# Stores of the mLSTM n moved behind the mixing, the layer norm constants loaded at the start, and the residual x loaded without a wait for stores

## The diff under test

- For the last chunk (c = 7) of an mLSTM head the new n is written to a buffer of its own, NPB, and no longer into SF. The 8 stores of n_p (128 elements of 4 bytes each) are issued after the loads of X1; before, two of them were issued at the end of each mLSTM head, behind its C.
- m_p and m_s are stored at the start of head 5, and no longer after the last head.
- LNGB has memory of its own and is loaded with the constants at the start, ahead of NSM.
- The loads of X1 wait for the last output (7, 7) and the last outer product (7, 15) on TensorE. Before, they waited for the last 4 stores of sample states, for the last C and n, for n_s, and for the last transposed chunk. The wait for the state stores moves to ScalarE's first normalisation, which writes X1T.

```diff
+    LNGB = AR.alloc([128, 4, 16], F32)
+    NPB = AR.alloc([128, 4, 2], F32)
...
-            e.scalar_tensor_tensor(SF[nxt][:, :, 256], old[:, :, 256], SD[:, c, h:h + 1], r[:, 256:258], ALU.mult, ALU.add).then_inc(PA.release("rows", hh, c), 1)
+            new = SF[nxt][:, :, 256] if c < 7 else NPB[:, h, :]
+            e.scalar_tensor_tensor(new, old[:, :, 256], SD[:, c, h:h + 1], r[:, 256:258], ALU.mult, ALU.add).then_inc(PA.release("rows", hh, c), 1)
...
-        e.wait_ge(*ln_in("ln"))
+        e.wait_ge(*const_sp("all"))
...
+                if bi == 0 and 0 in i:
+
+                    for j in range(NSLOT):
+                        e.wait_ge(*sst_out[(127 - j) % NSLOT]("sst", 7, 15 - j))
+                    e.wait_ge(*sf_out("sf", 7))
...
-        e.wait_ge(*small_out("ns"))
+        e.wait_ge(*small_out("ms"))
...
-        for out, in_ in ((SQ, c_sq), (RMASK, c_rmask)):
+        for out, in_ in ((SQ, c_sq), (RMASK, c_rmask), (LNGB, ln_d)):
...
-                    e.wait_ge(*(PA.emptied("st", hh, 7) if ret else PA.emptied("rows", hh, 7)))
-                    if ret:
-                        e.dma_start(out=dst, in_=SF[0][:, :, 0:256]).then_inc(sf_out.done("sf", hh), 16)
-                    else:
-                        e.dma_start(out=dst, in_=SF[0][:, :, 0:256]).then_inc(sf_out.done("sf0", hh), 16)
-                        e.dma_start(out=bass.AP(o_n_p.tensor, h * 256, [[1, 128], [1, 1]]), in_=SF[0][:, 0, 256:257]).then_inc(sf_out.done("sf1", hh), 16)
-                        e.dma_start(out=bass.AP(o_n_p.tensor, h * 256 + 128, [[1, 128], [1, 1]]), in_=SF[0][:, 1, 256:257]).then_inc(sf_out.done("sf", hh), 16)
+                    e.wait_ge(*PA.emptied("st", hh, 7))
+                    e.dma_start(out=dst, in_=SF[0][:, :, 0:256]).then_inc(sf_out.done("sf", hh), 16)
+                if hh == 5 and t == 0:
+                    e.wait_ge(*dve_step("mch", "own", 7))
+                    e.dma_start(out=o_m_p, in_=MCH[0:1, 8, :]).then_inc(small_out.done("mp"), 16)
+                    e.wait_ge(*dve_step("smt"))
+                    e.dma_start(out=o_m_s, in_=s_mt).then_inc(small_out.done("ms"), 16)
...
-        for i in range(NSLOT):
-            e.wait_ge(*sst_out[(127 - i) % NSLOT]("sst", 7, 15 - i))
-        e.wait_ge(*sf_out("sf", 7))
-        e.wait_ge(*small_out("ns"))
-        e.wait_ge(*PB.emptied("ytr", 7, 8))
-        e.dma_start(out=LNGB[:], in_=ln_d).then_inc(ln_in.done("ln"), 16)
+
+        e.wait_ge(*PO.filled("o", 7, 7))
+        e.wait_ge(*PA.filled("outer", 7, 15))
         for i in range(8):
             e.dma_start(out=X1[:, 2 * i:2 * i + 2, :], in_=xt_own[:, 2 * i:2 * i + 2, :]).then_inc(x1_in[i].done("x1", i), 16)
+        e.wait_ge(*dve_step("nnew", 7))
+        e.dma_start(out=o_n_s, in_=NSM[:]).then_inc(n_out.done("ns"), 16)
+        e.wait_ge(*PA.emptied("rows", 7, 7))
+        for h in range(4):
+            for j in range(2):
+                e.dma_start(out=bass.AP(o_n_p.tensor, h * 256 + j * 128, [[1, 128], [1, 1]]), in_=NPB[:, h, j:j + 1]).then_inc(n_out.done("np", h, j), 16)
```

More of the change, by code:

```diff
@@ L253, in build_once @@
     TMPF = [AR.alloc([128, 384], F32) for _ in range(5)]
-    LNGB = AR.alloc([128, 4, 16], F32)
     LNA = AR.alloc([128, 2, 16], F32)
@@ L273, in build_once @@
     x1_in = [Sig(nc, "x1_in%d" % i, tab, 16) for i in range(8)]
-    ln_in = Sig(nc, "ln_in", tab, 16)
+    n_out = Sig(nc, "n_out", tab, 16)
     pt_in = Sig(nc, "pt_in", tab, 16)
@@ L1541, in sp @@
+                    e.dma_start(out=dst, in_=SF[0][:, :, 0:256]).then_inc(sf_out.done("sf", hh), 16)
[4 more added lines that the diff above has]
+                    e.dma_start(out=o_m_s, in_=s_mt).then_inc(small_out.done("ms"), 16)
                 if g + NSLOT - 1 < 128:
                     load_state(g + NSLOT - 1)
-        e.wait_ge(*dve_step("mch", "own", 7))
@@ L1561, in sp @@
                 e.dma_start(out=y_fm[:, 4 * q:4 * q + 4, t0:t0 + nn], in_=X1[:, 4 * q:4 * q + 4, t0:t0 + nn]).then_inc(y_out.done(bi, q), 16)
+        e.wait_ge(*n_out("np", 3, 1))
         e.wait_ge(*y_out(2, 3))
```

## The program it belongs to

```python
def mlstm(q, k, v, ig, lf, C0, n0, m0):
    def step(carry, inp):
        C, n, m = carry
        ...
        C = sd[..., None, None] * C + jnp.einsum('bhs,bhsd,bhsv->bhdv', sw, kc, vc)
        n = sd[..., None] * n + jnp.einsum('bhs,bhsd->bhd', sw, kc)
        return (C, n, m_new), h
...
mix = jnp.einsum('bte,ed->btd', jnp.concatenate([ret_o, m_o], axis=-1).astype(x.dtype), w_out)
x1 = layer_norm(DEEPNORM_ALPHA * x + mix, ln1_g, ln1_b)
ff = jnp.einsum('btf,fd->btd', jnp.square(jax.nn.relu(jnp.einsum('btd,df->btf', x1, w_ff1))), w_ff2)
pe = jnp.einsum('btp,pd->btd', p, w_pe) * jax.nn.sigmoid(jnp.einsum('btd,de->bte', x1, w_pe_gate))
x2 = layer_norm(DEEPNORM_ALPHA * x1 + ff + pe, ln2_g, ln2_b)
```

## Baseline

| what | value |
| --- | --- |
| median of 3 runs | 2331.91 us (2324.88 to 2339.7) |
| the profiled execution | 2331.74 us |
| its span, slowest core (7) | 2329.4 us |
| spans of the 8 cores | 2303.7 to 2329.4 us |
| TensorE busy | 2137.8 us (92%) |
| VectorE busy | 1007.2 us (43%) |
| first load of X1 issued by SyncE | at 1107.4 us |
| output projection on TensorE | from about 1106 us |

### One profiled run, no edit

One profiled execution on the slowest core, in us unless ns is written; L12 is line 12 of the kernel. 1 busy time (PEld: TensorE's weight loads), 2 busy tenths in 40 slices (PEclk: granted clock), 3 DMA queues, 4 the chain that ended last, 5 costly groups with the idle time before them and its releaser, 6 DMA issues.

```text
span 2329.4 us, 42386 instructions; the slowest of 8 cores (2303.7 to 2329.4 us)
## 1 busy us (share of the span) xinstructions
PE 2137.8 (92%) x14658; PEld 1391.6 (60%) x14658; DVE 1007.2 (43%) x2394; ACT 580.4 (25%) x1294; POOL 239.6 (10%) x414
## 2 busy tenths in 40 slices
PE   5899999999899888974998999999999999999895
PEld 2454576666566666642654666666666666666554
DVE  1241125556545454555477532333333333232377
ACT  0001012542434535363134211101001010101135
POOL 2220022121100000011000000000000000000000
PEclk9999999999899999975999999999999999999997
DMA  9576463773755657347922534444444444444512
GB/s 170 85 107 96 82 108 99 169 144 98 168 128 137 145 108 142 87 112 161 231 37 54 96 69 73 75 79 74 73 73 77 76 75 73 74 77 78 100 41 107
DMA packets 119950, 236.34 MB, mean 101 GB/s; under 512 B 10274, under 2 KB 90274, under 8 KB 112194
## 3 DMA queue, kind: packets, MB, share of 16 engines
q0 software_dynamic: 38016, 144.40, 38.1%
q1 hardware_dynamic: 46914, 55.68, 8.3%
q10 hardware_dynamic: 34816, 33.56, 4.5%
HBM read 333.75 MB, written 44.24 MB: 162 GB/s over the span
## 4 chain that ended last, share of the span: by engine, by line
PE 79%; DMA 7%; DVE 5%; issue 5%; ACT 3%; ACTq 0%; POOL 0%; DVEq 0%; another core or an unknown queue 0%; SPq 0%; POOLq 0%
PE ps L631 19%; PE ps L640 15%; PE ps L416 9%; PE ps L378 9%; PE ps L422 8%; PE ps L592 4%; PE ps L617 3%; PE ps L655 2%; PE ps L652 2%; DMA n_p<-arena 2%; DMA arena<-xt_pre 1%; PE ps L497 1%; PE ps L509 1%; DMA C_s<-arena 1%; DMA arena<-st_C 1%
## 5 line engine op out<-in xcount | busy, mean ns | idle before, releaser
L631 PE MATMUL ps<-arena 128*128 128x384 bf16 (+1 forms) x3072 | 452.6, 310 | 0.0
L631 PEld LDWEIGHTS ps<-arena 128*128 128x128 bf16 x3072 | 300.6, 98 | 150.8
L640 PE MATMUL ps<-arena 128*128 128x384 bf16 (+1 forms) x2304 | 339.5, 310 | 2.9 <-issue 2.9
L422 PE MATMUL ps<-arena 128*128 128x256 bf16 (+1 forms) x2304 | 292.6, 284 | 3.7 <-issue 3.6
L640 PEld LDWEIGHTS ps<-arena 128*128 128x128 bf16 x2304 | 225.0, 98 | 117.4 <-issue 4.5
L1375 ACT ACTIVATE arena<-ps 128x384 f32<-128x384 f32 (+1 forms) x192 | 88.4, 460 | 705.7 <-PE ps L631 705.7
L422 PEld LDWEIGHTS ps<-arena 128*128 128x128 bf16 (+1 forms) x2304 | 224.9, 101 | 56.3 <-issue 19.5
L378 PE MATMUL ps<-arena 128*128 128x512 bf16 x1024 | 227.8, 384 | 30.1 <-DMA arena<-xt_pre 24.0
L1150 DVE TENSOR_TENSOR arena<-arena 128x384 bf16<-128x384 f32 (+1 forms) x192 | 99.9, 520 | 353.9 <-ACT arena L1375 353.9
L416 PE MATMUL ps<-arena 128*128 128x384 bf16 (+1 forms) x1536 | 239.6, 311 | 0.0
L1163 DVE TENSOR_TENSOR arena<-arena,ps 128x384 f32<-128x384 f32 (+1 forms) x288 | 148.3, 515 | 202.0 <-PE ps L640 159.1
(11 more groups left out here) (185 smaller groups left out, 2033.1 us busy)
## 6 DMA issues: line engine op xcount, KB each, us to landing
arena<-w_ff_t POOLq DMA_DIRECT2D x128, 512.0 KB, 6.2
arena<-w_in_t POOLq DMA_DIRECT2D x48, 1024.0 KB, 11.6
arena<-st_ret SPq DMA_DIRECT2D x64, 256.0 KB, 3.8
retS_s<-arena ACTq DMA_DIRECT2D x64, 256.0 KB, 3.7
arena<-st_C SPq DMA_DIRECT2D x64, 256.0 KB, 3.5
C_s<-arena ACTq DMA_DIRECT2D x64, 256.0 KB, 2.8
arena<-xt_own SPq DMA_DIRECT2D x8, 1040.0 KB, 15.3
arena<-w_out_t POOLq DMA_DIRECT2D x16, 512.0 KB, 11.3
```

The source lines that it names most:

```text
L422: ins = e.matmul(PU.t[b][0:np_, 0:256], XT[:, dt, i * 128:i * 128 + np_], W[:, dt, :], start=(dt == 0), stop=(dt == 15))
L631: ins = e.matmul(PF.t[b][:, 0:nn], W[:, kt, :], X1T[:, kt, t0:t0 + nn], start=(kt == 0), stop=(kt == 15))
L640: ins = e.matmul(PF.t[b][:, 0:nn], W[:, fl, (dt % 2) * 128:(dt % 2) * 128 + 128], HT[:, s % 2, fl, t0:t0 + nn], start=(fl == 0), stop=(fl ...
```

## Timing with the edit

Faster: a run takes 0.51% less time than it did.

The change makes the kernel faster by half a per cent: the ratio to the kernel before is 0.9949, with a 95% interval of 0.9933 to 0.9964. Six of its 12 runs took 2315.73 to 2319.05 us, the profiled one 2319.05 us; in the other six the cores of one die ran at a lower granted clock, and such runs of any kernel are left out of every ratio, median and mean of this document.

What follows compares the result with a forecast made beforehand. The prediction took TensorE to bound most of the span. Only the 4.3 us at the head boundaries counted, all else 0: 2331.9 - 4.3 = 2327.6 us, given as 2327.5 us, with a range of 2319 to 2336 us.

Steps and rivals of the forecast that it cites:

- the boundaries of the mLSTM heads: Between heads, VectorE's chunk 1 of the next head waits until the n stores land; 4.3 us counted as won.
- the earlier x: At the output projection's start, x comes some 10 us earlier; counted 0, since TensorE sets the pace there.
- the earlier constants: Layer norm constants, for which ScalarE waited 4.7 us at the output projection, loaded at the start; counted 0.
- held as long by the store of C: At head boundaries, VectorE waits equally for C; with constants delaying TensorE's gates 4.7 us, about 2337 us; no separate chance.
- the stores' length in the chain of waits: At head boundaries, the chain gives the n stores 2% of the span, some 47 us, said not to be the gain.
- the one term: At head boundaries, VectorE's two idle waits for the n stores, 4.3 us in all, counted as won.
- the rest of that time runs beside work that goes on anyway: At head boundaries, n store time beyond VectorE's 4.3 us idle, of some 47 us, was said to overlap other work.

## Looking back

### Why the prediction was right in direction and wrong in size

The prediction was 2327.5 us, some 4.3 us less than before, in a range of 2319 to 2336 us. Measured were 2315.73 to 2319.05 us, a ratio of 0.9949: some 12 us less.

The main cause is the stores of n at the ends of the mLSTM heads, and of these the packets. Each store writes 128 elements of 4 bytes as packets of their own. Issued at the head ends with nothing waiting for them, they brought the time back to 2327.96 us (ratio 0.9997). The same stores with as many bytes in one packet each took 2319.38 us (0.9951). Beside the small packets the other transfers of the core slow down: on the slowest core before, a state store took 13.8 us to land (median over 30 us at a head end), and 2.7 us on the same core of the changed kernel.

Point by point:

- That the boundaries of the mLSTM heads were the place was right. With the n stores alone moved the kernel took 2317.62 us, and with everything but them changed 2331.27 us.
- That the earlier x and the earlier constants are worth nothing was right: everything but the n stores changed gave a ratio of 1.0014. VectorE's wait of 10.6 us for x turned into longer waits for TensorE (47.7 us, before 35.2).
- That VectorE might instead be held as long by the store of C, the way in which the forecast saw no gain, did not come about: on no core of the changed kernel did VectorE wait for it.
- That the stores' length in the chain of waits, some 47 us, is not what would be won was right too.
- The step that failed is the size of the one term: "VectorE stood idle for them only twice, 4.3 us in all", and "the rest of that time runs beside work that goes on anyway". It priced the stores by the engine that waited for them by name. The rest did not run beside the work for free: the state loads and stores of the next head ran slowly for some 10 us, and what they held is listed under other names: in head 5 the slowest core's VectorE waited 1.9 us for n, and 2.2 us more for a state load. From 800 to 1100 us it waited 4.3 us for n and 18.8 us for state loads; on the same core of the changed kernel it waited 12.0 us for state loads. The term that was put at 4.3 us measured 13.9 between the slowest cores of the two kernels (276.0 us from head 5's first state update to the last of head 7, against 262.1).
- The wait itself is priced about right: VectorE held for 2.8 us in two heads, with no stores near, made these heads 3.6 and 3.2 us longer. The surplus goes with 3.4 us of half clock behind each hold. The price does not turn 4.3 us into 12.
- The forecast didn't weigh that the slowest of 8 cores counts. In the profiled executions the mean over the cores of heads 5 to 7 fell by 5.7 us only (101.9 + 98.4 + 66.6 against 99.3 + 96.9 + 65.0); the slowest core had been hit hardest (106.2 and 101.4 us in heads 5 and 6), and it made the time. Over the runs the mean core gained 6.1 us (2315.8 to 2309.7) and the slowest 10.8 (2326.0 to 2315.2): the stores also set the cores apart. The hold of VectorE, which fell on all cores alike, cost the mean core as much as the stores (2315.6), but the slowest took only 2321.1 us.

What stays open: by which path the slow transfers reach TensorE on each core. With the stores at the head ends and no wait for them one core lost time in TensorE's wait of 5.4 us for ScalarE, whose own releaser the profile doesn't name, though its state transfers landed nearly as fast as without the stores; the slowest lost it in head 7, where VectorE waited 23.6 us for state loads (15.1 us on the slowest core of the changed kernel). It also stays open why one core is hit harder than another, and what makes the small packets slow their neighbours. The Trainium skill, "DMA: Bandwidth & Descriptors", section "Specifications", says that below 512 B a transfer is a read-modify-write; no run here shows whether that is the reason.

### What to carry to other kernels

A small store that nobody waits for can still cost: look at how long the transfers beside it take to land, not only at who waits for it by name. Put stores of one element per partition where the DMA queues are not on the path, or lay them out as rows, and test the packets apart from the wait, since removing the wait alone brought nothing measurable here. With several cores, price a disturbance on the core that it hits worst.

### What was unexpected of the hardware

- Two stores of 512 bytes each, 128 packets apiece, were followed by some 10 us in which the DMA engines were busy for 0.90 of the time at 96 GB/s; without them it was 0.40 at 109 GB/s. The same stores in rows gave 0.22 at 69 GB/s. The Trainium skill, "DMA: Bandwidth & Descriptors", section "Rules for kernel authors", has a strided last dimension lower to one descriptor per element. These stores take one element from each partition, and the trace shows the like: in rows, 8 stores made 1,136 packets fewer, 142 per store; 127 of them are 128 elements against one row, the other 15 no run accounts for.
- The same 8 stores of small packets behind the mixing took up to 25.5 us to land, and cost nothing that the time shows: the kernel without any store of small packets of n took 2319.38 us, the changed one 2315.73 to 2319.05 us.
- A hold of VectorE of 2.8 us, which let TensorE idle, was followed on every core by 3.4 or 6.8 us at a granted clock of 0.50.
